# A hybrid decoder step: the matrix engine's unrolled unit sequences turned into hardware loops

### Which function is being tuned?

```python
D_MODEL = 1024; D_FF = 4 * D_MODEL; DEPTH = 2

def _odd_mixer(hn, s0, lb, pad_front, chunk, w_in, w_out, hg_norm):
    q, f, iv, gz = jnp.split(hn @ w_in, [HG_F, 2 * HG_F, 2 * HG_F + HG_V], axis=-1)
    ...
    return o.reshape(b, L, HG_V) @ w_out, s_new

def _sq_relu_mlp(x, w_up, w_down):
    return jnp.square(jax.nn.relu(x @ w_up)) @ w_down
...
for l in range(DEPTH):
    # norm, mixer (even or odd), residual add, norm, then:
    h = h + _sq_relu_mlp(norm(h), w_up[l], w_down[l])
```

### What was edited?

TensorE's instruction stream of three stages becomes loops. In each of the two feed-forward stages step 0 stays written out and steps 1 to 3 become one hardware loop over `i` with a body of 16 units; in the odd layer's projections groups 1 and 2 become one loop with a body of 8 units. In a loop the values that `w_lo`, `bank_free` and `hid_split` are compared with depend on a register. The waits for the first unit's input tiles and the norm's matmuls belong to step 0 alone, as before. Matmuls, their order, the tiles and all other engines' programs stay as they are.

```diff
@@ pe_odd
-            for i in range(1, 3):
+            with nc.tensor.Fori(1, 3) as i:
                 for j in range(GROUP):
                     pe_unit(u0, GROUP, i, j, X_SPLIT)
@@ pe_ffn
             def step(i):
                 for j in range(GROUP):
-                    pe_unit(u0, STEP, i, j, X_SPLIT, x_tiles(3 * n + 3) if i == 0 and j == 0 else None)
-                    if i == 0 and j == 0:
+                    pe_unit(u0, STEP, i, j, X_SPLIT, x_tiles(3 * n + 3) if j == 0 and isinstance(i, int) else None)
+                    if j == 0 and isinstance(i, int):
                         pe_norm(2 * n + 1)
                 for j in range(GROUP, STEP):
                     pe_unit(u0, STEP, i, j, HID, (lambda k: nc.tensor.wait_ge(
                         sg("hid_split"), 4 * GROUP * n + GROUP * i + k + 1)) if j == GROUP else None)
-            for i in range(STEPS):
+            step(0)
+            with nc.tensor.Fori(1, STEPS) as i:
                 step(i)
```

### What does the profiler show before the change?

How to read it: one execution, slowest core, us unless ns; L and a number is a source line. 1 busy time by engine, 2 the same in 40 slices (tenths; PEclk the granted TensorE clock), 3 DMA queues, 4 the chain that set the end, 5 groups by cost and what they waited for, 6 DMA issues and landing times.

```text
span 1867.0 us, 34300 instructions
## 1 busy us (share of the span) xinstructions
PE 1733.9 (93%) x14366; PEld 1629.5 (87%) x14366; DVE 975.6 (52%) x1584; ACT 624.3 (33%) x1088; POOL 262.8 (14%) x315
## 2 busy tenths in 40 slices
PE   6899987799899999999999999688879999999996
PEld 6888855698899999999999997566679999999996
DVE  6599858673554454544542232476545445444443
ACT  5234525342442121212322225567533212121221
POOL 1135300261110000000010000655301000000001
PEclk9999969897999999999999999677779999999998
DMA  7112220100322222222222222111122222222221
GB/s 215 35 57 68 92 68 1 46 3 1 114 74 81 85 84 80 80 79 80 80 73 86 80 79 69 36 58 63 37 79 71 87 81 80 79 80 80 80 79 53
DMA packets 37361, 133.21 MB, mean 71 GB/s; under 512 B 4832, under 2 KB 7856, under 8 KB 36704
## 3 DMA queue, kind: packets, MB, share of 16 engines
q1 hardware_dynamic: 35552, 122.11, 20.0%
q0 software_dynamic: 1088, 6.25, 0.9%
q10 hardware_dynamic: 576, 2.73, 0.4%
HBM read 119.90 MB, written 10.84 MB: 70 GB/s over the span
## 4 chain that ended last, share of the span: by engine, by line
PE 80%; DVE 11%; issue 3%; ACT 2%; DMA 1%; SPq 1%; POOL 1%; DVEq 0%; ACTq 0%; POOLq 0%
PE ps L419 63%; PE ps L1763 3%; PE ps L2177 1%; DMA ring<-in_w 1%; DVE arena L1325 1%; PE ps L2166 1%; DVE best L1327 1%; PE ps L908 1%; DVE wsp L405 1%; PE ps L931 1%; PE ps L928 1%; DVE arena L697 1%; PE ps L2192 1%; PE ps L2193 1%; PE ps L1279 1%
## 5 line engine op out<-in xcount | busy, mean ns | idle before, releaser
L419 PE MATMUL ps<-x_hi,wsp 128*128 128x296 f32 x4096 | 741.8, 302 | 26.6 <-DVE wsp L405 15.1
L419 PEld LDWEIGHTS ps<-x_hi,wsp 128*128 128x128 f32 x4096 | 620.2, 190 | 34.9 <-DVE wsp L405 26.9
L401 ACT ACTIVATE wsp<-ring 128x1024 fp32r<-128x1024 f32 x200 | 212.0, 1061 | 876.7 <-PE ps L419 852.3
L419 PE MATMUL ps<-x_lo,wsp 128*128 128x296 f32 x2048 | 448.3, 300 | 0.0
L419 PE MATMUL ps<-hid,wsp 128*128 128x296 f32 x3072 | 420.7, 299 | 0.0
L419 PEld LDWEIGHTS ps<-hid,wsp 128*128 128x128 f32 x3072 | 419.8, 188 | 0.0
L419 PEld LDWEIGHTS ps<-x_lo,wsp 128*128 128x128 f32 x2048 | 335.4, 190 | 0.0
L405 DVE TENSOR_TENSOR wsp<-ring,wsp 128x1024 fp32r<-128x1024 f32 x200 | 246.9, 1235 | 57.6 <-ACT wsp L401 56.5
L501 DVE TENSOR_TENSOR arena<-ps,arena 128x592 f32<-128x592 f32 x64 | 49.6, 775 | 221.2 <-PE ps L419 221.2
L562 DVE TENSOR_SCALAR sq<-ps 128x592 f32<-128x592 f32 x64 | 49.6, 775 | 203.8 <-PE ps L419 203.8
L300 POOL TENSOR_TENSOR rn<-sq 128x592 f32<-128x592 f32 x4 | 6.9, 1735 | 834.2 <-ACT sq L282 834.2
(11 more groups left out here) (361 smaller groups left out, 1963.3 us busy)
## 6 DMA issues: line engine op xcount, KB each, us to landing
ring<-in_w SPq DMA_DIRECT2D x200, 512.0 KB, 3.3
arena<-in_shgrn SPq DMA_DIRECT2D x8, 512.0 KB, 3.6
out_hgrn_s<-arena SPq DMA_DIRECT2D x8, 512.0 KB, 2.8
arena<-in_kvpages SPq DMA_DIRECT2D x16, 192.0 KB, 2.5
h<-in_x SPq DMA_DIRECT2D x4, 592.0 KB, 8.4
out_y<-xn SPq DMA_DIRECT2D x1, 2368.0 KB, 7.0
arena<-in_sdelta POOLq DMA_DIRECT2D x1, 2048.0 KB, 7.6
out_delta_s<-arena POOLq DMA_DIRECT2D x1, 2048.0 KB, 7.4
```

The costliest lines, as they stand in the source:

```text
L401: nc.scalar.activation(wsp[:, j % 2, 0, :], ring[:, j % SLOTS, :], ACT.Copy).then_inc(w_hi, 1)
L419: mm = nc.tensor.matmul(ps[:, 2 * (j % 2) + e, 0:HALF], a[:, k * P:(k + 1) * P], b[:, k, e * HALF:(e + 1) * HALF], start=(k == order[0] an ...
```

### How fast was the old version?

| | us |
|---|---|
| median of 3 runs | 1868.79 |
| lowest and highest | 1864.81, 1871.43 |
| the profiled execution's own time | 1868.79 |
| its span in the profile | 1867.0 |
| TensorE matmuls busy in the span | 1733.9 (93%) |
| VectorE busy | 975.6 (52%) |
| ScalarE busy | 624.3 (33%) |

### What did the forecast say?

The prediction took TensorE to bound the touched stages, so its loop cost lands on the path: five backward jumps at 2.5 us make 12.5 us, register additions zero; 1868.8 + 12.5 = 1881.3 us, predicted as 1881 us, range 1870 to 1896.

### Did it help?

Slower: a run takes 0.69% more time than it did.

The changed kernel took 1880.64 us (median of 7 runs, 1877.15 to 1883.07) beside 1868.79 us before (7 runs, 1864.58 to 1871.59). The ratio is 1.0069, with a 95% interval from 1.0055 to 1.0084: slower by 11.85 us by the medians. The execution that was profiled took 1884.89 us, its span is 1883.1 us, so its lines show somewhat more than the medians do.

The account below looks back on a forecast made before the run.

Parts of the forecast that it names:

- What bounds the stages: In the touched stages TensorE bounds the kernel; VectorE's jump hides in its 3.84 us wait, TensorE's loop cost lands on the path.
- The number of jumps that cost: Five backward jumps on TensorE, two in each feed-forward stage and one in the odd layer, each charged 2.5 us.
- no longer at hand: At TensorE's backward jumps, the loop's instructions (a 16-unit body is 1,536) were taken to need fetching, 2.5 us a jump.
- The cost of a jump that does cost: A TensorE jump back was put at 2.5 us, beside the 2.5 us a 192 KB load takes to land.
- The register additions: Additions ahead of TensorE's waits, counted as zero; on the far side 0.1 us at each of 112 units adds 11 us.
- The strongest way to end not slower: Queued matmuls cover most of each TensorE jump, under 1 us each is left: 1871 us; chance of within 0.3% 0.28.

### Why was the prediction right in its sum and wrong in its steps?

The main cause of the slowdown: the hardware loop of the second feed-forward stage lies across 8 blocks of 256 instructions, so TensorE fetches its body again, 8 or 9 blocks, at each of its two backward jumps. It stops for about 2 us twice at each jump and runs for some time at the lower clock behind it. The body is 1,578 instructions, 6.2 blocks; whether it touches 7 blocks or 8 depends on the slot, the place within its block, at which the loop's first instruction, its head, stands. With only the heads of the two feed-forward loops moved, the kernel is as fast as before (slot 16 of a block, body in 7 blocks: ratio 1.0002, interval 0.9990 to 1.0015, 88 blocks fetched in all) or loses twice as much (slot 238, body in 8: ratio 1.0118, interval 1.0100 to 1.0136, +23.7 us, 124 blocks). The changed kernel itself fetched 105; that its second loop lies in 8 blocks and its first in 7 is worked out from the built program and the matmuls that ran between its stops.

**What bounds the stages: right.** The prediction held that TensorE bounds them, that the other engines' jumps hide in their waits for it, and that whatever a loop costs TensorE lands on the path. TensorE's stops stand in the chain that ended last at their full length: in it the second stage grew from 412.45 to 426.42 us.

**The number of jumps that cost: wrong.** The prediction charged five jumps 2.5 us each. Three of them cost nothing: the first feed-forward stage, with two jumps, takes 419.84 us as a loop and written out, and the odd layer's projections, with one, 152.52 beside 152.23 us (151.00 as a loop in two other kernels). With the second stage written out and these loops kept, the kernel took 0.9996 of the time before (0.9984 to 1.0008). The step that failed is the assumption, made without a reason, that the body (1,536 instructions by the prediction, 1,578 in the built program) is "no longer at hand" at every jump back. It is at hand where it lies in 7 blocks: TensorE's instruction queue brought 11 blocks in 200 us of the first stage when written out, and none when looped. The odd layer's body, half as long, costs nothing either.

**The cost of a jump that does cost: too small.** The estimate of 2.5 us was made for one fetch, from the 2.5 us that a load of 192 KB took to land. A jump to a body in 8 blocks stops TensorE twice, by my reading once for the head's block and once for the next: 1.84 and 1.81 us of idle at the first jump in the profile, 2.06 and 2.34 at the second. And the granted clock fell: it was 1.00 (2.4 GHz) before the jump and through the first stop and 0.54 (near 1.2 GHz) behind the second, so that 765 matmuls took 106.70 and 107.09 us and not 104.3. In the profiled executions this makes (426.42 - 412.45) / 2 = 7.0 us a jump; by the medians, 11.85 / 2 = 5.9, and 23.7 / 4 = 5.9 in the kernel with four such jumps. Why the profiled executions show 7.0 and the medians 5.9 is open. So the sum of 12.5 us for 11.85 measured is luck, two errors that cancelled: 5 x 2.5 in place of 3 x 0 and 2 x 5.9. With both loops in 7 blocks the kernel took 1869 us, with both in 8 it took 1892 us, and nothing in the prediction told these apart. The first is just outside the range that was given.

**The register additions: right.** They were counted as zero, with 0.1 us for each of 112 looped units as the risk. The first stage, with 48 looped units, takes 419.84 us with them and without. (The added instructions do count in the body's length.)

**The strongest way to end not slower: right in its time, not in its cause.** It had queued matmuls cover most of each jump. Where a jump is free here no block is fetched, so no fetch has to be covered; where there is a fetch, about 2 us of stop are left, twice. The kernels that lost nothing, with heads at slots 16 and 190 (1869.08 and 1868.93 us), did end near the 1871 us that was given for that case.

The Trainium skill ("Runtime: NRT & Kernel Launch", section "Instruction fetch mechanics") gives TensorE 128 KiB of instruction memory, refilled in blocks of 16 KiB, which is 8 blocks. The runs agree with that: a body in 7 blocks with one fetched ahead would fit and is not fetched again, one in 8 would not and is, and the packets are 16.4 KB (1.72 MB / 105). The same section has a taken branch fetch its target when that lies outside a window of two pages. For TensorE the measurement decides otherwise: a jump back over 6 block boundaries fetched nothing (no packet in 200 us of the first stage's loop).

That the fetch ahead is what pushes out the block with the loop head is inferred from the 7-to-8 limit and from a block that came some 4 us ahead of the jump; it is not shown. The runs show that the limit lies between a body that ends 6.9 blocks and one that ends 7.1 blocks behind the start of its first block. No head was placed between slots 190 and 238, so a harm of a head within some 18 slots of its block's end, whatever the number of blocks, isn't ruled out by a run of its own; that the whole body is fetched again, 9 blocks a jump, speaks against it.

### What carries over to other kernels?

In this kernel a long hardware loop on TensorE was free as long as its body lay in at most 7 blocks of 256 instructions, and cost about 6 us a jump when it reached into an 8th, on an engine that bounds the stage. To find out where a body lies, count two instructions for each matmul of the kind used here (the profile has a weight load beside each), and fix the head's slot, so that an edit ahead of the loop can't push it over. When a loop's cost is to be estimated, first ask whether the body stays loaded (does the instruction queue fall silent in the loop?), and only then what a fetch costs. A stop on a TensorE that was busy can cost more than its length: here some 4 us of stop were followed by 2.4 to 2.8 us lost at the lower clock; and a sum that comes out right says nothing of its terms until each was measured alone.

### What did the runs show of the hardware that was not expected?

- TensorE keeps some 101 KB of code (1,578 instructions at 64 bytes, 16.4 KB for 256) through a whole loop: 0 blocks fetched in 200 us, 11 when the same steps are written out.
- Moving the two feed-forward loops by less than a block changes the kernel's time by 1.2% (heads at slots 16 and 238: 1869.08 and 1892.27 us), with the loop bodies and all other engines' programs the same.
- One stop is followed by a second: 3 matmuls (8 with the head at slot 238) ran behind the first, and TensorE stopped again for 0.83 to 2.34 us.
